# A hybrid decoder layer on 8 cores: a new SBUF map and weight ring of 19 slots, low halves written over their slots, SSM factors and inputs spread by matmuls

### What does this kernel compute?

```python
h = rms_norm(x, attn_norm)
u, q, kc, vc, ks, vs, kw, vw, gates = jnp.split(h @ w_in, IN_SPLITS, axis=-1)
# s5_glu: 64 groups of 16 channels and 64 states, lam = a_re + i a_im, ab = exp(lam dt)
f = (ab - 1) / lam                                     # complex factors
bb = f[..., None] * b
bu = jnp.einsum('blgh,gph->blgp', ug, bb)
# state[t] = ab * state[t-1] + bu[t] (associative scan), y = Re(state c) + d * ug
a, b = jnp.split(gelu(y) @ w_glu + b_glu, 2, axis=-1)
y_ssm = a * sigmoid(b)
# nsa_mixer: 16 heads of 64 over 4 kv heads; compressed keys by a block MLP (w1, w2),
# selected blocks and a window, each softmax(q k + bias) v, summed with sigmoid gates
x = x + concat([y_ssm, y_nsa]) @ w_out
h = rms_norm(x, ffn_norm)
x = x + (silu(h @ w_gate) * (h @ w_up)) @ w_down       # D_FF = 5632
return rms_norm(x, final_norm)
```

### What was edited?

The ring has 19 places, ten of them open at once at the start; four places (GIVEN_UP) are handed over to SSM tiles for a while. A low half is written over its own slot, so a slot is free only when its matmuls are done. f no longer goes through DRAM: matmuls with a 0/1 matrix (pick) spread it, and matmuls with the identity fill up. GpSimd makes four low halves instead of nine. The queries, states and loads are in another order; all eight GLU slots now come ahead of the two w1 slots, and three of the four v slots behind them. The SBUF map changes with it. The core of the diff, with blank lines left out:

```diff
-STREAM += [("kc", 0), ("q", 0), ("q", 1), ("kc", 1), ("q", 2), ("q", 3), ("vc", 0), ("q", 4), ("q", 5), ("vc", 1),
-           ("q", 6), ("q", 7), ("ks", 0), ("ks", 1), ("kw", 0), ("kw", 1)]
-STREAM += [("v", 0)] + [("glu", n) for n in range(4)] + [("w1", 0), ("w1", 1), ("v", 1)]
-STREAM += [("glu", n) for n in range(4, UT)] + [("v", 2)] + [("out", n) for n in range(4)] + [("v", 3)]
-STREAM += [("out", n) for n in range(4, KT)] + [("ffn", n) for n in range(8 * ROUNDS)] + [
-    ("down", n) for n in range(JT * ROUNDS)]
+STREAM += [("q", 0), ("q", 1), ("q", 2), ("q", 3), ("kc", 0), ("q", 4), ("q", 5), ("kc", 1), ("q", 6), ("q", 7)]
+STREAM += [("vc", 0), ("vc", 1), ("ks", 0), ("ks", 1), ("kw", 0), ("kw", 1), ("v", 0)] + [("glu", n) for n in range(UT)]
+STREAM += [("w1", 0), ("w1", 1), ("v", 1)] + [("out", n) for n in range(4)] + [("v", 2)]
+STREAM += [("out", n) for n in range(4, 8)] + [("v", 3)] + [("out", n) for n in range(8, KT)]
+STREAM += [("ffn", n) for n in range(8 * ROUNDS)] + [("down", n) for n in range(JT * ROUNDS)]
...
-QUERIES_AFTER = {8: (0, 1), 9: (2, 3), 10: (4, 5), 11: (6, 7)}
-STATES_AFTER = {8: (0, 1), 9: (2, 3), 10: (4, 5), 11: (6, 7)}
-POOL_FROM = 23
-FIRST = 5
-RING_AT = list(range(0, 8 * FIRST, 8)) + [120, 151, 131, 159, 40, 48, 56, 64, 80, 88, 112, 104]
-ONCE = (15, 16)
-FREED = {("kc", 0): [(15, "u")], ("q", 4): [(16, "weights")], ("q", 7): [(5, "states"), (6, "states"), (8, "states")],
-         ("v", 0): [(7, "own states"), (9, ("input", 0))]}
-FREED.update({("v", n): [(9 + n, ("input", n))] for n in range(1, 4)})
-FREED["v", 3] += [(13, ("input", 3)), (14, ("input", 3))]
-TAKES = [(b, None) for b in range(FIRST)]
+LO_ON_POOL = (33, 35, 37, 39)
+RING_AT = [147, 155, 163, 171, 0, 8, 16, 24, 32, 84, 112, 104, 139, 120, 40, 48, 56, 64, 76]
+GIVEN_UP = {0: 1, 1: 2, 2: 2, 3: 2}
+FREED = {("u", 3): [(8, None), (9, None)], ("q", 5): [(10, "u")], ("kc", 1): [(11, "weights"), (12, "blocks")],
+         ("glu", 1): [(1, "c")], ("glu", 2): [(0, "own states")], ("glu", 3): [(13, "y")],
+         ("out", 7): [(3, "keys")], ("out", 11): [(2, "mixed")]}
+FREED.update({("v", n): [(14 + n, ("input", n))] for n in range(4)})
+FREED["v", 3] += [(18, ("input", 3))]
+TAKES = [(b, None) for b in range(8)]
 for _i in range(SLOTS):
-    if TAKES[_i][0] not in ONCE:
-        TAKES.append((TAKES[_i][0], ("slot", _i)))
+    _b = TAKES[_i][0]
+    if [b for b, _ in TAKES[:_i + 1]].count(_b) != GIVEN_UP.get(_b):
+        TAKES.append((_b, ("slot", _i)))
     TAKES += FREED.get(STREAM[_i], [])
...
+def block_of(m):
+    return m // 2 + HALF // 4 * (m % 2)
...
+        low = {(b, h): at(RING_AT[b] + 4 * h, f"low{b}_{h}", [P, SLOT // 2], F32R)
...
             if i in SPLIT:
-                low_ready(engine, 2 * SPLIT.index(i))
-                low_ready(engine, 2 * SPLIT.index(i) + 1)
+                engine.wait_ge(half_used, 2 * SPLIT.index(i) + 2)
...
-            def load_f(half):
-                for s in range(STEP):
-                    for g2 in range(2):
-                        to = f_half[32 * s + H * g2:32 * s + H * (g2 + 1)].rearrange("p r i s -> p r (i s)")
-                        of = bass.AP(f_turn.tensor, (2 * HALF * half + g2) * STEP * 2 * NS + s * 2 * NS,
-                                     [[0, H], [2 * STEP * 2 * NS, HALF], [1, 2 * NS]])
-                        sp.dma_start(to, of).then_inc(f_half_in, 16)
...
                 if i == place("u", 5):
...
-                if i == place("u", 6):
+                if i == place("q", 2):
                     sp.wait_ge(h_done, 4)
                     sp.wait_ge(xo_done, 1)
                     load_b(0)
-                if i == place("kc", 0):
-                    sp.wait_ge(f_out, 16)
-                    load_f(0)
-                if i == place("vc", 0):
-                    sp.wait_ge(wt_done, 2)
                     load_b(1)
-                    load_f(1)
-                if i == place("glu", 0):
+                if i == place("glu", 3):
+                    sp.wait_ge(s_ps, 8)
                     sp.wait_ge(blk_done, 8)
+                    sp.dma_start(c_sb[:].rearrange("p r i h -> p (r i h)"), c_in[:, :]).then_inc(c_sem, 16)
+                    sp.dma_start(bglu[:], bglu_in[:, :]).then_inc(bg_in, 16)
+                if i == place("glu", 5):
                     sp.wait_ge(bias_out, 16)
-                    sp.dma_start(c_sb[:].rearrange("p r i h -> p (r i h)"), c_in[:, :]).then_inc(c_sem, 16)
+                    sp.wait_ge(rot_done, 1)
...
+            input_weights(0)
+            pool.wait_ge(sum_ps, 1)
+            pool.wait_ge(bias_out, 16)
+            pool.wait_ge(f_ps, 4)
+            nc.gpsimd.memset(up[:, :, NCH:], 0.0).then_inc(zero_done, 1)
+            input_weights(1)
+            input_weights(2)
+            input_weights(3)
...
+            def factors(n):
+                act.wait_ge(f_ps, n + 1)
+                if n >= 2:
+                    act.wait_ge(wt_done, n - 1)
+                bank = 4 + 2 * (n % 2)
+                copy(f_sb[:, n % 2].rearrange("p r i s -> p (r i s)"),
+                     ps[:, bank:bank + 2, :].rearrange("p b c -> p (b c)")).then_inc(f_done, 1)
+            def spread(q):
+                copy(up[:, q::4, 0:NCH], ps[:, 4 + q, 0:UT * NCH].rearrange("p (t c) -> p t c", c=NCH))
...
+            dve.wait_ge(turned_ps, 1)
+            dve.wait_ge(zero_done, 1)
+            for q in (0, 1):
+                nc.vector.tensor_copy(up[:, q::4, 0:NCH], ps[:, 4 + q, 0:UT * NCH].rearrange("p (t c) -> p t c", c=NCH))
+            for q in (0, 1):
+                last = nc.vector.tensor_copy(up[96:128, q::4, NCH:], u_t[32 * q:32 * q + 32, :, OLD:])
+            last.then_inc(upd_done, 1)
+            tt(du[:], u_t[:, :, OLD:], d_col.unsqueeze(2).broadcast_to([P, UT, OWN]), ALU.mult).then_inc(du_done, 1)
+            lo(18)
+            keep(8)
+            lo(19)
+            powers(5)
+            for m in range(0, 8, 2):
+                chunk_sum(m)
+                chunk_sum(m + 1)
+                lo(20 + m)
+                if m < 6:
+                    keep(9 + m // 2)
+                lo(21 + m)
+            lo(28)
+            keep(12)
+            lo(29)
+            dve.wait_ge(rot_done, 1)
+            v_re = zv[:, 0]
...
+            lo(30)
+            keep(13)
+            lo(31)
+            old_state()
...
+            keep(14)
+            dve.wait_ge(v_im_done, 1)
+            step(tt(zv[:, 0, :, 0], zv[:, 0, :, 0], st[:, 0], ALU.add))
+            step.then(tt(zv[:, 1, :, 0], zv[:, 1, :, 0], st[:, 1], ALU.add))
...
+                                             ).then_inc(scan_done, 1)
+            dve.wait_ge(scan_done, 2)
+            lo(32)
...
+            tt(bu[:, g, 1], bu[:, g, 1], decay[:, g], ALU.add).then_inc(states_done, 1)
+            dve.wait_ge(proj_done, 12)
+            dve.wait_ge(states_done, 1)
+            dve.wait_ge(x_im_done, 1)
+            keep(15)
+            blocks(0)
...
+            def factors(n):
+                if n == 0:
+                    pe.wait_ge(rows_f_done, 1)
+                    pe.wait_ge(pick_in, 16)
+                    pe.wait_ge(cols_done, 1)
+                    pe.wait_ge(tot_done, 1)
+                    pe.wait_ge(rcol_done, 1)
+                    pe.wait_ge(bias_done, 1)
+                if n >= 2:
+                    pe.wait_ge(f_done, n - 1)
+                for j in range(QP // 2):
+                    for s in range(STEP):
+                        for hf in range(2):
+                            g = slice(32 * hf, 32 * hf + 32)
+                            r = HALF * hf + QP // 2 * n + j
+                            last = mm(ps[32 * s:32 * s + 32, 4 + 2 * (n % 2) + hf, P * j:P * (j + 1)],
+                                      pick[g, 32 * (r % HALF):32 * (r % HALF) + 32],
+                                      rows_f[g, s].rearrange("p i s -> p (i s)"))
+                last.then_inc(f_ps, 1)
+            def turn_inputs():
+                pe.wait_ge(f_done, 4)
+                pe.wait_ge(proj_done, UT)
+                for q in range(4):
+                    for s in range(STEP):
+                        last = mm(ps[32 * s:32 * s + 32, 4 + q, 0:UT * NCH].rearrange("p (t c) -> p t c", c=NCH),
+                                  ident[:, 32 * q:32 * q + 32], u_t[:, :, s:OLD:STEP])
+                last.then_inc(turned_ps, 1)
...
+            first_half(0)
+            first_half(1)
...
+            tile(4)
+            factors(0)
+            factors(1)
+            tile(5)
+            factors(2)
+            tile(6)
+            factors(3)
+            tile(7)
+            for n in range(4):
+                queries(n)
+            half(16)
+            turn_inputs()
+            half(17)
+            queries(4)
+            queries(5)
+            states(0)
+            states(1)
+            tile(9)
+            queries(6)
+            queries(7)
+            states(2)
+            states(3)
+            tile(10)
```

(211 more changed lines are left out.)

369 lines of the change are left out of this document (105 added, 264 removed).

### What did one profiled run look like?

The page is one execution under the profiler, slowest core; times in us unless marked ns, Lnnn a source line. Parts: engine busy times, 40 slices in busy tenths (PEclk is TensorE's granted clock), DMA queues, the critical chain, the costliest instruction groups (busy, mean ns, idle before and its releaser), DMA issues.

```text
span 674.3 us, 8305 instructions; the slowest of 8 cores (667.3 to 674.3 us)
## 1 busy us (share of the span) xinstructions
PE 468.5 (69%) x3610; PEld 239.0 (35%) x3610; DVE 184.4 (27%) x276; ACT 108.9 (16%) x189; POOL 135.3 (20%) x142
## 2 busy tenths in 40 slices
PE   2989689798498988666665566665566756566555
PEld 1889689697255462221211121211121100000000
DVE  3887869999935401000000000000000000000000
ACT  4733644244014312000000000000000000000001
POOL 5684949785511100000000000000000000000000
PEclk9999969888799958655565555555555655555556
DMA  8998799994499999999999999999999999999993
GB/s 223 313 240 168 278 227 332 273 324 155 147 310 334 333 340 343 325 340 335 342 337 331 333 339 341 339 336 320 342 340 340 336 316 341 342 339 343 331 327 111
DMA packets 35612, 205.10 MB, mean 304 GB/s; under 512 B 3889, under 2 KB 10353, under 8 KB 11896
## 3 DMA queue, kind: packets, MB, share of 16 engines
q1 hardware_dynamic: 34664, 203.38, 92.2%
q10 hardware_dynamic: 688, 0.62, 0.6%
q0 software_dynamic: 224, 0.57, 0.3%
HBM read 203.58 MB, written 0.98 MB: 303 GB/s over the span
## 4 chain that ended last, share of the span: by engine, by line
DMA 59%; PE 10%; DVE 2%; ACT 1%; issue 1%; POOL 0%; SPq 0%; DVEq 0%; ACTq 0%
DMA ring<-stream 59%; PE ps L1158 9%; DVE kk L854 1%; PE ps L1161 0%; POOL w_lo L455 0%; ACT L827 0%; ACT vtok L623 0%; SPq L369 0%; ACT w_hi L623 0%; ACT ptc L623 0%; DVE ksw L854 0%; ACT pr L713 0%; DVE lg L854 0%; ACT junk L824 0%; DVE nmax L1020 0%
## 5 line engine op out<-in xcount | busy, mean ns | idle before, releaser
L1158 PE MATMUL ps<-ring,h_t 128*32 128x256 f32 x1408 | 163.6, 616 | 98.2 <-DMA ring<-stream 96.7
L1158 PEld LDWEIGHTS ps<-ring,h_t 128*32 128x32 f32 x1408 | 52.6, 156 | 202.8 <-DMA ring<-stream 143.4
L1158 PE MATMUL ps<-ring,ff_t 128*32 128x512 f32 (+1 forms) x360 | 83.8, 1027 | 51.4 <-DMA ring<-stream 51.3
L1158 PE MATMUL ps<-h_parts,w_hi 128*128 128x256 f32 x512 | 74.5, 300 | 6.7 <-DVE ksw L854 3.6
L854 DVE TENSOR_TENSOR ff<-ps,sg 128x128 f32<-128x128 f32 x11 | 3.2, 292 | 263.5 <-ACT sg L843 263.5
L1158 PEld LDWEIGHTS ps<-h_parts,w_hi 128*128 128x128 f32 x512 | 69.0, 205 | 9.8 <-DVE ksw L854 4.0
L1158 PEld LDWEIGHTS ps<-ring,ff_t 128*32 128x32 f32 x360 | 9.4, 139 | 125.9 <-DMA ring<-stream 93.7
L854 DVE TENSOR_TENSOR w_lo<-ring,w_hi 128x1024 fp32r<-128x1024 f32 x31 | 45.4, 1473 | 16.1 <-ACT w_hi L623 15.9
L623 ACT ACTIVATE w_hi<-ring 128x1024 fp32r<-128x1024 f32 x40 | 41.5, 1052 | 39.8 <-PE ps L1158 29.3
L843 ACT ACTIVATE sg<-ps 128x128 f32<-128x128 f32 x11 | 3.1, 278 | 259.8 <-PE ps L1158 259.8
L1133 DVE RECIPROCAL stat<-stat 128x1 f32<-128x1 f32 x2 | 0.3, 164 | 141.5 <-ACT stat L827 141.5
(11 more groups left out here) (211 smaller groups left out, 403.9 us busy)
## 6 DMA issues: line engine op xcount, KB each, us to landing
ring<-stream SPq DMA_DIRECT2D x183, 1024.0 KB, 33.5
ring<-stream SPq DMA_DIRECT2D x6, 512.0 KB, 17.0
xt<-xt SPq DMA_DIRECT2D x4, 512.0 KB, 12.1
b_half<-b SPq DMA_DIRECT2D x2, 1024.0 KB, 7.1
f_half<-f_turn SPq DMA_DIRECT2D x16, 128.0 KB, 8.1
bias_copies<-bias_sb ACTq DMA_DIRECT2D x1, 576.0 KB, 7.1
c_sb<-c SPq DMA_DIRECT2D x1, 512.0 KB, 13.2
bt<-bias_copies SPq DMA_DIRECT2D x4, 128.0 KB, 12.4
```

The source lines that it names most:

```text
L1158: return nc.tensor.matmul(o, a, b, start=start, stop=stop)
```

### How long did it take before?

| what | value |
|---|---|
| time, median of 2 (range) | 674.81 us (674.59 to 675.04) |
| the profiled execution: its own time | 676.12 us |
| its slowest core's span (core 3; all cores 667.3 to 674.3) | 674.3 us |
| busy PE / PE weight load / VectorE / ScalarE / GpSimd | 468.5 / 239.0 / 184.4 / 108.9 / 135.3 us |
| moved by DMA | 205.10 MB, mean 304 GB/s |
| chain that ended last | DMA 59%, PE 10%, VectorE 2%, ScalarE 1% of the span |

### What did the forecast say?

The weight stream bounds the kernel, which ends a fixed time after its last pause, at the first GLU slot. 674.8 - 6.5 + 3.1 = 671.4, less 1 to 2 us, gave 670 us, 8 times in 10 between 659 and 679.

### Faster or slower?

The edit hardly moved the run time (-0.49%).

| what | before | after |
|---|---|---|
| median of all runs (range) | 674.59 us (672.61 to 678.01, 27 runs) | 671.55 us (668.94 to 676.42, 28 runs) |
| ratio, 95% interval | | 0.9951 (0.9938 to 0.9965) |
| the profiled execution: its own time | 676.12 us | 672.47 us |
| span of its slowest core | 674.3 us (core 3) | 670.7 us (core 7) |
| mean of the eight cores' spans | 670.9 us | 667.1 us |

What follows compares the result with a forecast made beforehand.

Steps and rivals of the forecast that it cites:

- the forecast sign: Whole kernel: faster, 670 us predicted; chance 0.2 of faster by over 2%, 0.73 of within 2%.
- The main cause: Weight stream: the kernel ends a fixed time after the stream's last pause, at the first GLU slot, less what is loaded.
- The 2 MB of f loads that fall away "bring nothing": Ring loads: the 2 MB of f loads fall into time in which the ring is the limit, and bring nothing.
- Last states 12 us earlier: End of the states: near 124 us instead of 136 us, by query pairs moved ahead and states at full clock.
- The matmuls that turn the inputs: TensorE, new factor matmuls: the sixteen that turn the inputs should take 2 us.
- The matmuls that spread f: TensorE, new factor matmuls: 128 of 128 columns should take about 4 us.
- That the states would run at the full clock: TensorE's states: 3.8 us instead of 7.1 us a pair, with the 7.9 us stall before the first states gone.
- The five low halves cost most of 8.5 us in the serial chain: VectorE: five low halves of 1.70 us, most behind the last chunk sum; of 12 us about 6.5 us are left.
- One load comes off the gain: Ring at the first GLU slot: load 34 now waits for that slot, so one load, 3.1 us, is lost.
- The 1 to 2 us that fewer gaps behind the moment were to give: Stream at 180 to 195 us: fewer gaps, with less unserialised VectorE work, take 1 to 2 us more off.
- The way to the other side: Before the readout: no stall removed, low halves and ring waits delay it 12 us, 690 us; slower by over 2% 0.07.

### Why was the prediction right, and where its steps were not?

The prediction said 670 us (659 to 679); 671.55 us was measured, with the forecast sign, 3.0 us less than before where 4.8 us had been forecast. That it came so near is in part luck, as errors in its sum cancelled: a gain and a cost ahead of the first GLU slot were both put 5 to 6 us too high, and a load that was to be lost was not, while 1.7 us went elsewhere. So it is judged step by step.

**The main cause.** The kernel ends when the weight stream ends, and before its last stretch the stream stands still until TensorE has used the first GLU slot: in both kernels 35 loads are issued by then, and the next one follows 2.0 us behind the first GLU matmul, on every core. That slot waits for VectorE's chain from the last states to the readout. The change brought the last states from 134.1 to 128.1 us and the first GLU matmul from 182.4 to 176.9 us (means of the cores). Three edits of the changed kernel moved this moment later: three more products in VectorE's chain by 3.1 us, 2 MB of additional traffic by 2.5 us, the inputs spread by copies again by 3.2 us. They made the kernel 4.4, 2.7 and 3.8 us slower, each uncertain by about 1.6 us. One more free place at that moment made it 3.7 us faster (uncertain by 2.3 us) with the moment unmoved. An edit that started two loads 2 to 3 us earlier but gave them no other place did not make it faster (1.4 us more). So the moment and the number of places are what counts. This step held.

The pause is not in one piece. Of the 35 loads the last two are issued 5.2 and 4.0 us ahead of the first GLU matmul in the kernel before, where they bridge the time up to it, and 7.3 and 7.0 us ahead in the changed kernel, where the stream then stops once more on most cores. Five us behind that matmul this has evened out: 158.8 and 158.9 MB are still to move.

**The 2 MB of f loads that fall away "bring nothing": only half right.** With 2 MB put back the kernel was 2.7 us slower, not 0 and not 6.2. At 65 to 85 us the stream was only just ahead, and ScalarE waited up to 7.3 us for slots; the last states came 2.6 us later. That run puts its bytes on the queue at other moments than f had, so it bounds their worth in the kernel before and doesn't measure it.

**Last states 12 us earlier: mis-sized, it was 6.0 us.** Three terms were off. The prediction started from core 3, on which the kernel before was late (136.5 us, mean 134.1 us). The matmuls that turn the inputs were put at 2 us: they took 6.6 us, 0.98 us for each of 448 columns that are read four apart, and as much at a granted clock of 0.50 as at 1.00. Two windows of core 7 (length, busy us of PE, PEld, DVE, ACT and POOL, granted clock, DMA share, GB/s), and the matmuls in them (shortest, median and longest in ns):

```profile
84.00:86.00 2.00, 2.00 (x16) 0.47 (x12) 0.00 (x0) 0.00 (x0) 2.00 (x2) 0.50 0.00 0
88.00:89.40 1.40, 1.40 (x9) 0.12 (x2) 0.00 (x0) 0.00 (x0) 1.40 (x2) 1.00 0.00 0
```

```profile
L1202 PE MATMUL ps<-u_t,cst x12: 967/977/992, 84.3 to 86.0; 128*32 128x448 f32 x12
L1202 PE MATMUL ps<-u_t,cst x8: 964/978/994, 87.5 to 88.4; 128*32 128x448 f32 x8
```

And they waited another 2.4 us for the last u tile, which VectorE had put behind a piece of the powers and a low half. So the first states started at 94.0 us, 8.7 us later than before (85.4 us).

A part of the wrong size is a slip in counting: the trace has two instructions for each float32 matmul of the program (32 for the sixteen that turn the inputs, 256 for the 128 that spread f), so the prediction's own row, 1.93 us for 32 instructions of 256 columns, gives 3.4 us and 7.7 us. The matmuls that spread f had been put at 4 us and took 4.3 us, so that term came out by luck.

What was gained lies behind the first states, where it was 34.0 us instead of 48.7 us up to the last: two query pairs less in between (1.9 us each), and no pair at the low clock. On core 3 the kernel before had two of these, each behind a stall (7.9 and 4.5 us) and each 7.1 us long at a granted clock of 0.50; in the changed kernel all four pairs took 3.7 to 3.8 us. That the states would run at the full clock is a step of the prediction that held. With the inputs spread by copies again the first states started 0.9 us earlier but at the low clock, the last came 3.6 us later and the kernel took 3.8 us more. So the matmuls are worth their time, by the clock, and they are the largest part of the 6.0 us. The early start of the ring is about 1 us of it (last states at 128.5 against 127.5 us without and with it). The rest, some 1.4 us, was not taken apart.

**The five low halves cost most of 8.5 us in the serial chain: half right.** The prediction took 5.5 us off for them. The low halves are there: between the last states and the first GLU matmul VectorE makes seven of them on every core instead of four, 11.5 us instead of 6.9 us. But the stretch is 48.9 us instead of 48.3 us, since VectorE's other work in it fell from 40.6 to 35.9 us (busy time, means of the cores). Of this 1.6 us are powers, which are now made earlier. The products with the chunk sums fell from 2.8 to 1.4 us and two small ones behind them from 1.2 to 0.3 us. In the kernel before they ran beside low halves of GpSimd, which makes one in this stretch now instead of four (3.3 instead of 10.9 us). First the kernel before, core 3, then the changed one, core 7:

```profile
152.08 3.63 DVE L854 TENSOR_TENSOR part<-agg,pow_out 128x256 f32<-128x256 f32 x4
157.06 1.78 DVE L854 TENSOR_TENSOR st<-st,cols 128x32 f32<-128x32 f32 x2
152.79 2.65 POOL L455 TENSOR_TENSOR w_lo<-ring,w_hi 128x1024 fp32r<-128x1024 f32 x1
156.34 2.35 POOL L455 TENSOR_TENSOR w_lo<-ring,w_hi 128x1024 fp32r<-128x1024 f32 x1 [0.90 <-ACT w_hi L623]
```

```profile
149.84 1.42 DVE L899 TENSOR_TENSOR part<-agg,pow_out 128x256 f32<-128x256 f32 x4
152.61 0.29 DVE L899 TENSOR_TENSOR st<-st,cols 128x32 f32<-128x32 f32 x2
```

GpSimd does nothing from 146 to 158 us there. The rows show the slowdown; that the low halves of GpSimd are its cause was not tested by an edit. Of the 6.0 us, 5.5 us thus reached the GLU, where the prediction had 6.5 of 12.

**One load comes off the gain: wrong.** Both kernels have 35 loads issued when the first GLU slot is used; the slip was that the place freed by the first v slot was forgotten. Instead, of the 5.5 us at the GLU only 3.75 us are found in the mean span (3.0 us in the medians): the stretch from the GLU to the end is 490.2 us instead of 488.5 us. Some 0.8 us of these 1.7 us are 0.26 MB by which the changed kernel's stream is behind from 40 us after the first GLU matmul on; the rest lies in the last 40 us. The rate from 300 to 650 us is the same (336.6 and 336.5 GB/s). No run settles the cause, and kernels with the same places differ by 1.2 us in this stretch on one chip (484.8 to 486.0 us), so it may be spread. The 1 to 2 us that fewer gaps behind the moment were to give did not come.

**The way to the other side** (ring waits and low halves put the readout 12 us later) did not happen; the first GLU matmul, right behind the readout, came 5.5 us earlier.

### What carries over to other kernels?

Where a stream through a ring sets the end, look for the last moment at which it stands still. Edits that moved this moment by 2.5 to 3.2 us moved the end by 2.7 to 4.4 us, and one more place that was free by then was worth 3.7 us, where a load takes 3.1 us. What makes the stream run fuller before that moment shows in the bandwidth (326 instead of 168 GB/s in a slice) and is given back in the next pause (67 GB/s), unless it makes the work ahead of the moment faster. Count what a new piece of work does to its neighbours, too: 6.6 us of matmuls brought the last states forward, as they kept TensorE at the full clock, and three low halves taken from GpSimd cost VectorE 4.5 us and came with 4.6 us less in its other work. Read such a moment on all cores: on single cores the last states came 2.8 to 11.9 us earlier, in the mean 6.0.

### What did the runs show of the hardware?

- Some of VectorE's operations with two SBUF inputs took four times as long while GpSimd worked: the same 128x512 product took 2.82 us beside GpSimd's low half and, in the kernel with three more products ahead of it, 0.69 us when GpSimd was idle. That chain was delayed by 7.5 us and brought the first GLU matmul only 3.1 us later. The Trainium skill, "SBUF — State Buffer", section "SBUF: two separate sides", says that the two engines share a port pair under an exclusive lock, and that of a VectorE operation with two SBUF inputs and a GpSimd operation that reads SBUF the one that starts first has it and blocks the other. The trace agrees, with these two numbers.
- Behind 8.06 us in which TensorE stood still, the granted clock was 0.50, the lower of its two levels, and 32 matmul instructions of 128x88 took 7.10 us; where it had worked on, the clock was 1.00 and they took 3.81 us.
- Matmul instructions of 448 columns that are read with a step of four took 0.98 us each, four side by side, with the granted clock at 0.50 from 84 to 86 us and at 1.00 from 88 us on alike; in the GLU, 512 contiguous columns took 0.59 us at the full clock and 1.06 us at half. So the clock did not limit the former. That the step did was not tried.
